# Attention with its sums of exponentials held in SBUF, and a third PSUM buffer for the scores

### What is the reference?

```python
def attend(qb):
    scores = jnp.einsum('bqhd,bkhd->bhqk', qb, k, preferred_element_type=jnp.float32)
    p = jax.nn.softmax(scores, axis=-1).astype(v.dtype)
    return jnp.einsum('bhqk,bkhd->bqhd', p, v)
```

### What was edited?

The running sum is kept in the SBUF tile `acc` from a block's first step on: the first step copies `e` into it, and every further step reads it from SBUF, adds `e` and writes it back. The wait for the block's product over the partitions, which frees this buffer of `acc` two blocks later, moves from the last step of a block to its first. The PSUM bank that held the sum becomes a third buffer for the scores, used in turn, and TensorE's wait before it writes a buffer looks three steps back in place of two, counted over the end of the loop's body.

```diff
--- before.py
+++ after.py
@@ -1023,6 +1023,7 @@
     PER = NG * NT
     RING = 4
     MB = 3
+    SCORES = 3
     LAG = 3
     TOP, LOW, SUM, DEN, ROW, INV = (2, 3, 4, 6, 7, 10) if NT == 8 else (2, 3, 4, 8, 9, 13)
     UNITS = [[u for u in range(NT) if 1 + u * (NT - 3) // NT == kt] for kt in range(NT)]
@@ -1050,10 +1051,9 @@
         nmx = m.sb("nmx", [P, CB])
         den = m.sb("den", [1, 2, BANK])
         rden = m.sb("rden", [P, 2, CB])
-        s_ps = [m.ps(f"s_ps{i}") for i in range(2)]
+        s_ps = [m.ps(f"s_ps{i}") for i in range(SCORES)]
         m_ps = [m.ps(f"m_ps{i}") for i in range(MB)]
         o_ps = [m.ps(f"o_ps{i}") for i in range(2)]
-        acc_ps = m.ps("acc_ps")
         if g:
             wraw = m.sb("wraw", [P, 2, BANK])
             scale = m.sb("scale", [P, len(WINDOWS)])
@@ -1279,9 +1279,13 @@
                 b, kt, h, j = at(s)
                 if kt == 0:
                     pe.wait_ge(row_done, it * NG + b + 1)
-                if from_start(it, s - 2):
-                    pe.wait_ge(exp_done, it * PER + s - 1)
-                out = s_ps[s % 2][:, :]
+                if s >= SCORES:
+                    back = SCORES
+                else:
+                    back = s + min(PER - x for x in range(PER) if x % SCORES == s)
+                if from_start(it, s - back):
+                    pe.wait_ge(exp_done, it * PER + s - back + 1)
+                out = s_ps[s % SCORES][:, :]
                 k_hi, k_lo = (k[h][0:QK + 1, l, kt * P:(kt + 1) * P] for l in range(2))
                 q_hi, q_lo = (q[h][0:QK + 1, l, cols(j)] for l in range(2))
                 nc.tensor.matmul(out, k_hi, q_hi, start=True, stop=False)
@@ -1375,7 +1379,7 @@
                 if from_start(it, s - RING):
                     act.wait_ge(lo_done, it * PER + s - RING + 1)
                     act.wait_ge(sum_done, it * PER + s - RING + 1)
-                nc.scalar.activation(e[:, s % RING, :], s_ps[s % 2][:, :], ACT.Exp, scale=SCALE).then_inc(exp_done, 1)
+                nc.scalar.activation(e[:, s % RING, :], s_ps[s % SCORES][:, :], ACT.Exp, scale=SCALE).then_inc(exp_done, 1)
 
             def high(it, s):
                 act.wait_ge(exp_done, it * PER + s + 1)
@@ -1465,14 +1469,13 @@
                 dve.wait_ge(exp_done, it * PER + s + 1)
                 if from_start(it, s - 1):
                     dve.wait_ge(sum_done, it * PER + s)
+                total = acc[:, b % 2, :]
                 if kt == 0:
-                    step = nc.vector.tensor_copy(acc_ps[:, :], e[:, s % RING, :])
-                elif kt < NT - 1:
-                    step = nc.vector.tensor_tensor(acc_ps[:, :], acc_ps[:, :], e[:, s % RING, :], ALU.add)
-                else:
                     if from_start(it, b - 2):
                         dve.wait_ge(den_ready, it * NG + b - 1)
-                    step = nc.vector.tensor_tensor(acc[:, b % 2, :], acc_ps[:, :], e[:, s % RING, :], ALU.add)
+                    step = nc.vector.tensor_copy(total, e[:, s % RING, :])
+                else:
+                    step = nc.vector.tensor_tensor(total, total, e[:, s % RING, :], ALU.add)
                 step.then_inc(sum_done, 1)
 
             def output(it, b):
```

### What did one profiled run look like?

How to read it: one execution, slowest core, us unless ns; L and a number is a source line. 1 busy time by engine, 2 the same in 40 slices (tenths; PEclk the granted TensorE clock), 3 DMA queues, 4 the chain that set the end, 5 groups by cost and what they waited for, 6 DMA issues and landing times. The chain is left out here.

```text
span 3884.8 us, 54537 instructions
## 1 busy us (share of the span) xinstructions
PE 3566.5 (92%) x19090; PEld 3095.3 (80%) x19090; DVE 2028.4 (52%) x3177; ACT 1882.6 (48%) x3261; POOL 1272.9 (33%) x1006
## 2 busy tenths in 40 slices
PE   8999798998999999979983899999999999999993
PEld 6999676666777777757762899999999999999992
DVE  3332345777888888832227544444444444444443
ACT  4333223886888888843330343443443443433433
POOL 1111045886888888942221000000000000000000
PEclk9999898998999999989995899999999999999996
DMA  7444699531222222035641445545544445445447
GB/s 244 157 157 90 208 379 330 109 69 26 50 50 44 45 44 50 6 112 179 181 149 44 152 141 162 156 146 162 151 150 138 144 151 161 152 150 162 148 122 276
DMA packets 368694, 539.12 MB, mean 139 GB/s; under 512 B 39618, under 2 KB 257010, under 8 KB 365566
## 3 DMA queue, kind: packets, MB, share of 16 engines
q1 hardware_dynamic: 340356, 448.80, 37.5%
q0 software_dynamic: 13824, 50.34, 5.4%
q10 hardware_dynamic: 14336, 37.77, 2.5%
HBM read 394.27 MB, written 142.48 MB: 138 GB/s over the span
## 5 line engine op out<-in xcount | busy, mean ns | idle before, releaser
L1531 POOL TENSOR_TENSOR att_pr<-att_e,att_pr 128x512 fp32r<-128x512 f32 x640 | 816.5, 1300 | 170.5 <-ACT att_pr L1384 161.4
L2246 POOL DMA_INDIRECT s_x<-moe_ye,moe_to_add x48 | 92.9, 1935 | 1438.1 <-DVE moe_ye L2467 1429.0
L1449 DVE TENSOR_REDUCE att_mx<-att_m_ps 128x1 f32<-128x512 f32 x640 | 423.2, 682 | 77.0 <-PE att_m_ps L1262 68.7
L2405 DVE TENSOR_TENSOR keep_wl<-keep_raw,keep_wh 128x1024 fp32r<-128x1024 f32 x380 | 440.0, 1221 | 33.6 <-ACT keep_wh L2335 33.5
L2335 ACT ACTIVATE keep_wh<-keep_raw 128x1024 fp32r<-128x1024 f32 x380 | 369.9, 1045 | 123.0 <-PE moe_d_ps L2312 123.0
L1378 ACT ACTIVATE att_e<-att_s_ps 128x512 f32<-128x512 f32 x640 | 379.0, 592 | 75.3 <-PE att_s_ps L1289 42.1
L1384 ACT ACTIVATE att_pr<-att_e 128x512 fp32r<-128x512 f32 x640 | 402.9, 630 | 17.9 <-issue 2.6
L1471 DVE TENSOR_TENSOR att_acc_ps<-att_acc_ps,att_e 128x512 f32<-128x512 f32 x544 | 374.7, 689 | 12.9 <-ACT att_e L1378 6.7
L2362 ACT ACTIVATE moe_silu<-moe_a_ps 128x384 f32<-128x384 f32 x128 | 63.0, 492 | 652.4 <-PE moe_u_ps L2285 652.4
L2443 DVE TENSOR_TENSOR moe_hf<-moe_u_ps,moe_silu 128x384 f32<-128x384 f32 x128 | 71.4, 558 | 543.6 <-ACT moe_silu L2362 543.5
L2283 PE MATMUL moe_a_ps<-moe_xh,keep_wh 128*128 128x384 f32 x1024 | 345.5, 337 | 2.1 <-DVE moe_xl L2413 2.1
(11 more groups left out here) (284 smaller groups left out, 7722.9 us busy)
## 6 DMA issues: line engine op xcount, KB each, us to landing
keep_raw<-w_gate SPq DMA_DIRECT2D x64, 1024.0 KB, 5.1
keep_raw<-w_up SPq DMA_DIRECT2D x64, 1024.0 KB, 7.6
keep_raw<-w_down SPq DMA_DIRECT2D x64, 1024.0 KB, 6.3
inp_raw<-w_ada SPq DMA_DIRECT2D x48, 512.0 KB, 6.0
s_ct<-inp_ct SPq DMA_DIRECT2D x24, 640.0 KB, 3.1
prj_ct<-s_ct SPq DMA_DIRECT2D x6, 2560.0 KB, 12.4
s_kn<-prj_out SPq DMA_DIRECT2D x24, 512.0 KB, 9.4
s_qn<-prj_out SPq DMA_DIRECT2D x24, 512.0 KB, 9.3
```

The lines of the kernel that those rows point to most:

```text
L1449: nc.vector.tensor_reduce(mx[:, u % CB, u // CB:u // CB + 1], m_ps[u % MB][:, :], AX, ALU.max).then_inc(max_part, 1)
L1531: nc.gpsimd.tensor_tensor(pr[:, s % RING, 1, :], e[:, s % RING, :], pr[:, s % RING, 0, :].bitcast(F32), ALU.subtract).then_inc(lo_done, 1)
L2405: nc.vector.tensor_tensor(wl[:, s, part, :], raw[:, s, part, :], wh[:, s, part, :].bitcast(F32), ALU.subtract).then_inc(w_lo_done, 1)
```

### How fast was the old version?

| | |
|---|---|
| Median of the runs | 3889.8 us |
| Profiled execution | 3886.55 us, span 3884.8 us |
| TensorE busy | 3566.5 us (92%) |
| VectorE busy | 2028.4 us (52%) |
| ScalarE busy | 1882.6 us (48%) |
| GpSimd busy | 1272.9 us (33%) |

### What happened to the run time?

The kernel now needs 6.6% more time.

The kernel after takes 4146.02 us (median of four runs, 4143.45 to 4150.28), against 3889.49 us before, beside it: 1.066 times the time, 95% interval 1.064 to 1.068. The profiled execution has a span of 4144.2 us.

A forecast was written before the change was run, and what follows sets the result against it. GpSimd was to become the bound: 32 long blocks lose 161 us and 16 short ones 29 us; less what the pauses between heads and the third buffer give back, about 180 us remain, so 4070 us, between 3990 and 4150.

The forecast's parts named there:

- The two engines exclude one another: In the attention, VectorE's add with two SBUF inputs and GpSimd's subtraction cannot run together; each add costs GpSimd 0.45 us.
- What one add costs GpSimd, 0.45 us: Seven GpSimd subtractions behind a VectorE weight piece took 9.27 us, against 8.82 without one; each running add costs this.
- the prediction's sum: GpSimd's time per block: long 28.6 us in place of 23.6, short 14.9 for 13.1; losses 161 and 29 us.
- The third score buffer gives a few microseconds: In the attention, a third buffer removes some of TensorE's waits, at most 34 and 14 us idle; a few microseconds back.
- GpSimd becomes the bound, about 180 us remain: In the attention's blocks GpSimd, slowed by the adds, sets the pace in place of TensorE; about 180 us loss remain.
- the pauses between heads: Between the attention's heads, some of GpSimd's added time disappears; no separate size given.
- The other side: Adds mostly fall into GpSimd's 170.5 us idle time, the buffer removes some waits: about 3880 us; chance of faster 0.04.

### Why was the prediction right, and what it left out?

The main cause of the 256 us: the running add reads both of its inputs from SBUF, and such an add waits until a running GpSimd subtraction has ended, and delays the next one. With one input taken from a PSUM bank of constants in its place, the output still in SBUF (and the accumulation left out), the kernel took 3891.3 us, 1.0008 times the time before (0.9998 to 1.0018).

- **The two engines exclude one another: right.** It was read from one instruction of the kernel before, the low part of a weight piece, with which VectorE waited and GpSimd lost 0.45 us. The trace of before holds eight such pieces; each ended 0.55 us after a GpSimd instruction had ended, and the subtraction behind each took 1.73 to 1.76 us, so the one was no accident. After the change the adds take 1134 ns in place of 689 on the mean and the subtractions 1543 in place of 1300. With the subtraction cut to an eighth of its columns, the same adds took 711 ns and the kernel 3895.1 us, so the add is not slow by itself. The Trainium skill's page "SBUF — State Buffer", section "SBUF: two separate sides", gives the reason as a shared pair of ports that a VectorE instruction with two SBUF inputs, or a GpSimd one that reads SBUF, holds for its whole length. The traces agree that each waits for the other, with these numbers, yet their records overlap in part: a turn cost GpSimd 0.40 to 0.45 us, and an add that does not wait takes 0.68.
- **What one add costs GpSimd, 0.45 us: about right.** With the reductions of the next block's maxima spread over 15 steps of a long block in place of 13, GpSimd ran without a gap in eleven of the 32 long blocks, at 1.66 us for each instruction, 0.40 us over the 1.26 before. Such a block lasted 28.27 us; the prediction's sum for it was 28.6.
- **The third score buffer gives a few microseconds: not shown.** With the sum in SBUF and two score buffers the kernel took 4149.7 us, against 4146.0 with three; the single runs of the two overlap (4141.1 to 4152.2 and 4143.5 to 4150.3). The gain that it would have had without the contention was not tried, since the old place of the sum and a third score buffer need nine PSUM banks.
- **GpSimd becomes the bound, about 180 us remain: too small, as VectorE was left out of the sum.** The loss was 256 us, since VectorE fell behind before GpSimd was full. It has a reduction of 0.68 us and an add in each step, and a step of 1.70 us has room for the two only if the add is ready when GpSimd's instruction ends. Three steps of a block have two reductions; in the middle of the long sequence they took 2.60, 2.34 and 2.95 us. The adds queued up, the maxima that the next block starts with came late, and TensorE stood still for them: in the long sequence 119.5 us in 32 waits, against 22.1 us in 11 before. The long sequence lost 205 us where the sum had 161, and the short one 53 where it had 29; the some 10 us that the prediction took off for the pauses between heads and the third buffer did not show either. With one step of two reductions in place of three the kernel took 4082.2 us, and the stages lost 160 and 32 us, close to the sum; as most of its long blocks still held a pause, that closeness is in part luck. So is it that the time of 4146.0 us still lies in the range, 4 us below its upper end of 4150: no term of the sum stands for the 76 us beyond 4070.
- **The other side, adds falling into GpSimd's idle time for about 3880 us:** it did not happen. GpSimd was busy 693 of 810 us in the long sequence before, so that most adds met a subtraction: after the change 442 of 592 took more than 0.75 us.

### What carries over to other kernels?

Look at where the operands of VectorE's two-input instructions lie before moving a tile out of PSUM: beside a GpSimd that is busy for most of the stage, the second SBUF input makes two parallel engines wait for one another at each step, even though the add without that wait takes as long as before (0.68 us). Moving the output alone cost nothing here. When two engines take turns, sum both of their rounds, and look for the steps in which one of them has more work than fits between two turns; a missed turn cost a whole instruction of the other engine here (2.95 us for 1.70, with a subtraction of 1.26), and what else waits in that engine's order, here the maxima, becomes late too.

### What did the runs show of the hardware beyond that?

A copy from SBUF to SBUF contends as well, with its single input. The first step's copy takes 417 ns in the median where GpSimd's subtraction is short, faster than the 683 ns that the copy into PSUM took before, but 1478 ns in the median beside the full subtraction. The first line below is of the run with the short subtraction, the second of the kernel after; each view is that of the sum's tile, with minimum, median and maximum in ns:

```profile
L1477 DVE COPY att_acc<-att_e x48: 415/417/504, 662.8 to 1668.9; 128x512 f32<-128x512 f32 x48
```

```profile
L1476 DVE COPY att_acc<-att_e x48: 417/1478/1579, 659.8 to 1913.9; 128x512 f32<-128x512 f32 x48
```

A pause of TensorE cost more than its own length here. Busy time and granted clock of the kernel after, around one block's end:

```profile
core 0: us, PE busy (x) PEld busy (x) DVE busy (x) ACT busy (x) POOL busy (x), PEclk, DMA share, GB/s
1395.00:1410.00 15.00, 14.28 (x57) 9.81 (x56) 15.00 (x19) 10.41 (x18) 14.70 (x10) 1.00 0.04 9
1410.00:1414.60 4.60, 0.91 (x6) 0.40 (x5) 4.60 (x9) 1.50 (x3) 2.09 (x2) 1.00 0.00 0
1414.60:1418.60 4.00, 4.00 (x14) 3.16 (x12) 2.43 (x3) 2.90 (x5) 2.31 (x2) 0.58 0.03 5
1418.60:1425.00 6.40, 6.40 (x29) 5.15 (x28) 5.22 (x7) 5.67 (x11) 5.89 (x5) 1.00 0.00 1
```

TensorE worked up to 1410 us and then stood nearly idle for 4.6 us; in the 4 us behind it the granted clock is 0.58, most of the stretch at the lower level of 1.2 GHz, and then it is full again. In these 4 us TensorE made 14 products, 3.5 per microsecond, against 4.5 in the next 6.4 us; one and the same product took 0.63 us in the one and 0.39 in the other:

```profile
1416.93 0.63 PE L1292 MATMUL att_s_ps<-keep_ahead 97*128 97x512 f32 x1
1420.52 0.39 PE L1292 MATMUL att_s_ps<-keep_ahead 97*128 97x512 f32 x1
```

This belongs to what a late maximum costs, and the sum of the prediction had nothing for it; how much of the loss it is was not tried.
